# Products of the depthwise convolution on VectorE instead of GpSimd, and another order of the convolution and attention projections

## The chip, the cores and the metric

The kernel runs on all 8 cores of one Trainium2 chip. Each core computes 64 tokens of the prompt and one sample token; every core reads all the weights. The metric is the device time in microseconds of the slowest core for one execution; lower is better.

## The reference

One layer of a hybrid decoder (float32, D = 1024, 512 prompt tokens, 8 sample tokens), cut to what matters here:

```python
xn = rmsnorm(x, norm1_g)
q, k, v, glu, gates = split(xn @ w_in)
q, k = rmsnorm(q, q_norm_g), rmsnorm(k, k_norm_g)     # per head, 3 groups x 8 heads x 64
glu_a, glu_b = split(glu)
u = glu_a * sigmoid(glu_b)
# branch A: three dilated window attentions, combined by their softmax denominators
a = attention(q, k, v) @ w_attn_out
# branch B: causal depthwise convolution, 31 taps
c = silu(layernorm(causal_dwconv(u, conv_w) + conv_b)) @ w_conv_out
h = x + (sigmoid(g_a) * a + sigmoid(g_c) * c) @ w_o
y = h + square(relu(rmsnorm(h, norm2_g) @ w_ff1)) @ w_ff2
```

Outputs are y, the key and value window buffers and the last 30 rows of u.

## The kernel before, in words

**Chunks.** All weights pass through the core as 76 chunks of 128 x 2048 float32 (1 MB), in an order written out by hand (ORDER, lines 77 to 90). Chunks 0 to 5, 7 and 9 are the GLU projection (each gives 128 channels of u), 6, 8, 10, 12, 14 and 16 the queries (Q, two chunks for each of three groups), 11, 13, 15, 17, 19 and 21 to 27 keys and values (KV, 12 chunks), 18, 20 and 28 to 33 the gates, 34 to 39 the attention and convolution projections (ATTN and CONV), 40 to 43 w_o (MERGE), 44 to 75 the two MLP matrices. KV_AT lists the chunks of KV, KV_END is 27.

**Split operands.** All chunks but GLU are multiplied in two parts: ScalarE copies the raw chunk to w_high in the format float32r (split_high, line 731), VectorE subtracts that copy from the raw chunk, which gives w_low, the remainder (split_low, line 936), and TensorE multiplies x_high and x_low with w_high (lines 538, 539 for KV; 570, 571 for the rest) and x_high with w_low (lines 543, 575). There are three w_high and two w_low buffers. ScalarE runs three chunks ahead of TensorE and VectorE two.

**Raw buffers and loads.** SyncE issues all weight loads in chunk order (line 449). Four raw buffers are used in turn (raw_buffers, line 171); a load waits until the chunk that its buffer held is used up, which is the end of its w_low for a split chunk. Two more buffers open later, at the chunks in RAW_MORE: one over the products' memory, whose first load waits until all eight sums of the convolution are made, one over x_low. From chunk 4 on each of 25 loads is followed by one piece of the copy of the old key and value buffers from memory to memory.

**Order on each engine.** ScalarE and VectorE walk the chunks e = 0, 1, ...: first jobs(e), which waits for chunk e's matmuls and reads them, then split_high(e + 3) or split_low(e + 2), then later(e). Each engine works strictly in that order. Tables such as SCORES_AT, PROBS_AT, CONV_SUM_AT and CONV_ACT_AT say behind which chunk a job stands. TensorE does small jobs in the middle of a chunk (AMID) or behind it (BEHIND). Accumulators rotate through four PSUM banks in chunk order, so a chunk may wait until an older one has been read.

**Convolution.** For each of 8 channel tiles, u holds the GLU output. GpSimd waits for u and multiplies a window of 64 positions by 31 taps in two instructions, 16 even and 15 odd taps, 128 x 1024 and 128 x 960 elements (line 1192), into one of two product buffers; VectorE sums over the taps (line 1137), at the chunks in CONV_SUM_AT. GpSimd also scales the queries by their gain (line 1174) and makes the sample token's products (line 1195), all in one program order. Mean, variance, norm, sigmoid and product then follow at CONV_MEAN_AT, CONV_VAR_AT and CONV_ACT_AT; c_high and c_low (line 940) are one and two chunks behind the last.

**Around the query.** Behind the second chunk of each group ScalarE copies the query (q_tok) and squares it (q_sq, line 753), VectorE sums the squares per head (line 994). Behind the last, ScalarE takes the inverse root, VectorE multiplies q_tok by it (line 1091), TensorE transposes it behind chunks 17 (two groups) and 18, and VectorE copies it into q_blk (lines 1004, 1005), which the scores (line 692) need.

**Gates.** At ATTN and CONV chunks VectorE multiplies the projection by its gate (a_tok at line 1030, c_tok at 1064) and merge adds both (line 1071); TensorE transposes merged behind the chunks in MERGED_T_AT.

## Time and profile before

| | |
|---|---|
| median of 3 runs | 344.43 us (343.41 to 345.04) |
| the profiled execution | 344.51 us, span 342.7 us on its slowest core |
| spans of the 8 cores | 337.5 to 342.7 us |
| TensorE busy | 311.0 us (91%) |
| VectorE busy | 247.7 us (72%) |
| ScalarE busy | 202.9 us (59%) |
| GpSimd busy | 66.4 us (19%) |
| moved by DMA | 92.67 MB, mean 270 GB/s |

The span runs from the first to the last instruction of one core. A row of the profile begins with the engine's line in the kernel; PE is TensorE, DVE is VectorE, ACT is ScalarE, POOL is GpSimd, SPq is the queue of SyncE. Brackets behind a row of the timeline give the idle time in front of it and whose work ended it. PEclk is the granted clock as a share of full speed. Two instructions of an engine overlap a little, so starts lie closer together than durations say.

### The profile page before, as it was taken

The numbers are of one execution on the slowest core, as the hardware profiler recorded it, in microseconds if no ns is written. First come the engines' busy times: TensorE is split into PE (matmuls) and PEld (weight loads), VectorE is DVE, ScalarE is ACT, GpSimd is POOL, SyncE is SP. The second block draws the span as 40 slices with busy tenths as digits, with TensorE's granted clock in tenths as the row PEclk, the third lists the DMA queues.
The fourth block names the chain that finished last, engine by engine and source line by source line (L and its number), as shares of the span: only waits on it lengthen the run. The fifth ranks groups of instructions, "written<-read, shape, count | busy, mean of one in ns | idle before, by whom it ended". The sixth has DMA issues, their size and how long they took to land.

```text
span 342.7 us, 4750 instructions; the slowest of 8 cores (337.5 to 342.7 us)
## 1 busy us (share of the span) xinstructions
PE 311.0 (91%) x1839; PEld 236.2 (69%) x1839; DVE 247.7 (72%) x217; ACT 202.9 (59%) x237; POOL 66.4 (19%) x41
## 2 busy tenths in 40 slices
PE   1798779985859999999999999999999999999994
PEld 1697758873748998999999777555556655555552
DVE  1575797896697967436346576899788998787884
ACT  3233442632753647655546768687769977876860
POOL 2004177997391400100110100000000000000000
PEclk9999998998998999999999999999999999999999
DMA  6999998999976999998999999999999999999951
GB/s 162 314 340 319 264 298 237 235 277 256 285 252 225 230 179 247 284 164 199 267 155 211 272 211 330 309 337 337 353 310 304 318 347 348 338 350 347 338 236 33
DMA packets 16480, 92.67 MB, mean 270 GB/s; under 512 B 2278, under 2 KB 4519, under 8 KB 6474
## 3 DMA queue, kind: packets, MB, share of 16 engines
q1 hardware_dynamic: 14844, 89.47, 89.4%
q10 hardware_dynamic: 1102, 1.76, 2.3%
q0 software_dynamic: 512, 1.13, 1.0%
q8 instruction: 15, 0.25, 0.3%
q14 instruction: 7, 0.06, 0.1%
HBM read 91.22 MB, written 8.06 MB: 290 GB/s over the span
## 4 chain that ended last, share of the span: by engine, by line
PE 60%; DMA 17%; DVE 11%; ACT 4%; issue 3%; SPq 3%; ACTq 1%; DVEq 0%
PE ps L575 10%; PE ps L570 10%; PE ps L571 9%; DMA w_raw_x_low<-weights 8%; DVE w_low L936 7%; PE ps L543 6%; PE ps L538 6%; PE ps L539 5%; DMA w_raw<-weights 5%; PE ps L523 4%; DMA xn<-xt 4%; PE ps L630 2%; ACT w_high L731 2%; PE ps L692 2%; DVE xn L955 1%
## 5 line engine op out<-in xcount | busy, mean ns | idle before, releaser
L936 DVE TENSOR_TENSOR w_low<-w_raw,w_high 128x2048 fp32r<-128x2048 f32 x50 | 124.8, 2500 | 11.2 <-ACT w_high L731 8.5
L731 ACT ACTIVATE w_high<-w_raw 128x2048 fp32r<-128x2048 f32 x50 | 95.7, 1914 | 34.9 <-DMA w_raw<-weights 27.3
L1192 POOL TENSOR_TENSOR prod<-u,par 128x1024 f32<-128x1024 f32 (+1 forms) x16 | 45.6, 2882 | 39.9 <-DVE u L961 28.3
L538 PE MATMUL ps<-x_high,w_high 128*128 128x258 f32 x192 | 49.6, 294 | 0.9 <-ACT q_sq L753 0.9
L539 PE MATMUL ps<-x_low,w_high 128*128 128x258 f32 x192 | 48.0, 286 | 0.0
L538 PEld LDWEIGHTS ps<-x_high,w_high 128*128 128x128 f32 x192 | 37.1, 193 | 1.9 <-ACT q_sq L753 1.1
L539 PEld LDWEIGHTS ps<-x_low,w_high 128*128 128x128 f32 x192 | 37.1, 193 | 0.3
L523 PE MATMUL ps<-xn,w_raw 128*128 128x158 f32 x224 | 32.5, 303 | 2.8 <-ACT glu_sig L767 1.7
L523 PEld LDWEIGHTS ps<-xn,w_raw 128*128 128x128 f32 x224 | 31.2, 193 | 3.8 <-issue 3.5
L543 PE MATMUL ps<-x_high,w_low 128*128 128x258 f32 x192 | 27.9, 289 | 5.2 <-DVE w_low L936 5.2
L543 PEld LDWEIGHTS ps<-x_high,w_low 128*128 128x128 f32 x192 | 25.3, 194 | 5.6 <-DVE w_low L936 5.6
L570 PE MATMUL ps<-w_high,h_high 128*65 128x512 f32 x64 | 25.5, 398 | 0.5 <-DVE h_low L940 0.5
L570 PE MATMUL ps<-w_high,hid_high 128*65 128x512 f32 x64 | 25.2, 393 | 0.0
L571 PE MATMUL ps<-w_high,hid_low 128*65 128x512 f32 x64 | 25.1, 393 | 0.0
L571 PE MATMUL ps<-w_high,h_low 128*65 128x512 f32 x64 | 25.1, 393 | 0.0
L936 DVE TENSOR_TENSOR w_low<-w_raw_products,w_high 128x2048 fp32r<-128x2048 f32 x10 | 22.9, 2288 | 1.9 <-ACT w_high L731 1.6
L570 PE MATMUL ps<-w_high,x_high 128*65 128x512 f32 x56 | 22.9, 409 | 0.1
L571 PE MATMUL ps<-w_high,x_low 128*65 128x512 f32 x56 | 22.1, 394 | 0.0
L731 ACT ACTIVATE w_high<-w_raw_products 128x2048 fp32r<-128x2048 f32 x10 | 19.1, 1914 | 3.0 <-DMA w_raw_products<-weights 1.5
L936 DVE TENSOR_TENSOR w_low<-w_raw_x_low,w_high 128x2048 fp32r<-128x2048 f32 x8 | 18.3, 2282 | 1.5 <-ACT w_high L731 1.2
L575 PE MATMUL ps<-w_low,x_high 128*65 128x512 f32 x56 | 17.1, 430 | 2.2 <-DVE w_low L936 2.2
L789 ACT ACTIVATE sq<-ps 128x258 f32<-128x258 f32 x12 | 4.6, 385 | 24.2 <-PE ps L543 24.2
(170 smaller groups left out, 479.3 us busy)
## 6 DMA issues: line engine op xcount, KB each, us to landing
w_raw<-weights SPq DMA_DIRECT2D x57, 1024.0 KB, 11.9
w_raw_products<-weights SPq DMA_DIRECT2D x10, 1024.0 KB, 12.3
w_raw_x_low<-weights SPq DMA_DIRECT2D x8, 1024.0 KB, 10.6
xn<-xt SPq DMA_DIRECT2D x4, 516.0 KB, 10.0
k_copy<-cache_k SPq DMA_DIRECT2D x8, 256.0 KB, 14.4
v_copy<-cache_v SPq DMA_DIRECT2D x8, 256.0 KB, 24.1
k_copy<-cache_k SPq DMA_DIRECT2D x4, 255.5 KB, 9.2
v_copy<-cache_v SPq DMA_DIRECT2D x4, 255.5 KB, 15.8
```

The lines of the kernel that those rows point to most:

```text
L523: mm = pe.matmul(acc(GLU, n, tile)[:, 0:GLU_N], w[:, k, tile, :], x, start=k == 0, stop=k == KT - 1)
L538: pe.matmul(out, w_high[:, k, tile, :], x_high[:, x_set, k, :], start=k == 0, stop=False)
L539: pe.matmul(out, w_high[:, k, tile, :], x_low[:, x_set, k, :], start=False, stop=False)
L543: mm = pe.matmul(out, w_low[:, k, tile, :], x_high[:, x_set, k, :], start=False, stop=k == KT - 1)
L570: pe.matmul(out, rows_high[:, k0 + k, :], w_high[:, k, :], start=first and k == 0, stop=False)
L571: pe.matmul(out, rows_low[:, k0 + k, :], w_high[:, k, :], start=False, stop=False)
L575: mm = pe.matmul(out, rows_high[:, k0 + k, :], w_low[:, k, :], start=False, stop=last and k == 3)
L630: mm = pe.matmul(out[:, 0:P], v_tok[:, i % 2, n // 2, n % 2, :], probs_t[:, n * P:(n + 1) * P], start=n == 0, stop=n == 2 * G - 1)
L692: mm = pe.matmul(scores_ps[:, g * KEYS:(g + 1) * KEYS], q_blk[:, g, p, :], k_feat[:, p % 2, g, 0:KEYS], start=True, stop=True)
L731: act.activation(high[s % HIGH][:, :], raw[b][:, :], ACT.Copy).then_inc(high_done, 1)
L936: dve.tensor_tensor(low[s % LOW][:, :], raw[RAW_BUFFER[c][0]][:, :], high[s % HIGH][:, :].bitcast(F32), ALU.subtract).then_inc(low_done, 1)
L1192: pool.tensor_tensor(prods[n % 2][:, :, t0:t0 + taps], windows(u[:, n, u0:u0 + OWN], taps), by_tap, ALU.mult).then_inc(prod_done, 1)
```

## The change

The convolution's products move from GpSimd to VectorE, directly in front of each sum, into one product buffer. The eight products and sums stand behind chunks 6, 8, 10, 12, 13, 15, 17 and 19 instead of the sums alone behind 4, 5, 7, 8, 9, 11, 12 and 13. The first additional raw buffer opens at load 25 instead of 21. GpSimd keeps the gain of the queries and the sample token's products. ScalarE's wait for the last sum ahead of v_feat of the third KV chunk goes, as the second product buffer, which lay over that memory, is no more. In ORDER, CONV 0,0, CONV 0,1 and CONV 1,0 go ahead of ATTN 0, then CONV 1,1 and ATTN 1; the weights are laid out in memory by ORDER, so their loads follow. The convolution's activation is one chunk earlier, and the gating and merging follow the new order.

```diff
--- before.py
+++ after.py
@@ -81,7 +81,7 @@
 for _j in range(PAIRS * G):
     ORDER += [(KV, _j, 0)] + _between[_j + 3:_j + 4]
 ORDER += [(GATE, n, half) for n in range(1, 4) for half in range(2)]
-ORDER += [(ATTN, 0, 0), (ATTN, 1, 0), (CONV, 0, 0), (CONV, 0, 1), (CONV, 1, 0), (CONV, 1, 1)]
+ORDER += [(CONV, 0, 0), (CONV, 0, 1), (CONV, 1, 0), (ATTN, 0, 0), (CONV, 1, 1), (ATTN, 1, 0)]
 ORDER += [(MERGE, 0, 0), (MERGE, 1, 0), (MERGE, 0, 1), (MERGE, 1, 1)]
 ORDER += [(FF1, n, half) for half in range(2) for n in range(3)] + [(FF1, 3, 0), (FF1, 3, 1)]
 for _n in range(4, 8):
@@ -123,7 +123,7 @@
 SCORES_AT = [KV_AT[4], KV_AT[7], KV_AT[10], KV_END + 1]
 PROBS_AT = [KV_AT[5], KV_AT[8], KV_AT[11], KV_END + 3]
 PV_AT = [s + 1 for s in PROBS_AT]
-CONV_MEAN_AT, CONV_VAR_AT, CONV_ACT_AT = KV_AT[7], KV_AT[9], KV_END + 4
+CONV_MEAN_AT, CONV_VAR_AT, CONV_ACT_AT = KV_AT[7], KV_AT[9], KV_END + 3
 BEHIND[CONV_MEAN_AT] += [("c_mean", 0)]
 BEHIND[CONV_VAR_AT] += [("c_var", 0)]
 for _p in range(PAIRS):
@@ -137,7 +137,7 @@
 BEHIND[S_PV_AT + 1] += [("s_pv", 2)]
 AMID[S_PV_AT + 2] += [("s_pv", 3)]
 GATE_AT = S_SCORES_AT + 1
-MERGED_T_AT = (AT[CONV, 1, 0], AT[MERGE, 0, 0])
+MERGED_T_AT = (AT[CONV, 1, 1], AT[MERGE, 0, 0])
 BEHIND[MERGED_T_AT[0]] += [("merged_t", 0)]
 BEHIND[MERGED_T_AT[1]] += [("merged_t", 1)]
 FF0 = AT[FF1, 0, 0]
@@ -158,14 +158,14 @@
 
 
 COPY_AT = 4
-CONV_SUM_AT = [4, 5, 7, 8, 9, 11, 12, 13]
+CONV_SUM_AT = [6, 8, 10, 12, 13, 15, 17, 19]
 assert len(set(CONV_SUM_AT)) == KT
 S_CONV_AT = KV_AT[5]
 
 
 RAW, HIGH, LOW = 4, 3, 2
 
-RAW_MORE = (21, 31)
+RAW_MORE = (25, 31)
 
 
 def raw_buffers():
@@ -268,7 +268,7 @@
         U0 = at
         u, at = place("u", [P, KT, GLU_N], F32, at)
         PROD0 = at
-        prod_0, at = place("prod_0", [P, OWN, CW], F32, at)
+        prod, at = place("prod", [P, OWN, CW], F32, at)
         at = PROD0 + 2 * 4 * D
         s_prod, at = place("s_prod", [P, KT, CW], F32, at)
         LN_N = 96
@@ -282,9 +282,6 @@
         c_sq, at2 = place("c_sq", [P, KT * ROWS + LN_N - ROWS], F32, U0)
         c_act, at2 = place("c_act", [P, KT, ROWS], F32, at2)
         assert at2 <= PROD0
-        prod_1, at2 = place("prod_1", [P, OWN, CW], F32, XN_END - 4 * OWN * CW)
-        prods = (prod_0, prod_1)
-        assert at2 <= XN_END
 
         k_feat, at2 = place("k_feat", [P, 2, G, XC], F32, XN0)
         v_feat, at2 = place("v_feat", [P, 2, G, XC], F32, at2)
@@ -791,9 +788,6 @@
 
                         act.wait_ge(kv_stored[p - 2], 32)
                         act.wait_ge(kv_new_done, 2 * (p - 1))
-                    if j == 2:
-
-                        act.wait_ge(conv_sum, KT)
                     act.activation(v_feat[:, p % 2, g, :], acc(KV, j, 1)[:, 0:XC], ACT.Copy).then_inc(v_done, 1)
                 if e in PROBS_AT:
                     p = PROBS_AT.index(e)
@@ -1024,13 +1018,16 @@
                 if e == S_SCORES_AT:
                     wait_aux(dve, ("s_scores", 0))
                     dve.tensor_reduce(one(S_MIN, HEADS), aux(("s_scores", 0))[0:HEADS, 0:S_ALL + G], AX.X, ALU.min).then_inc(s_min, 1)
+                if kind == CONV and half == 1:
+                    gate_conv(n)
                 if kind == ATTN:
                     dve.wait_ge(*gate_ready(0, n))
                     cols = slice(n * HALF, (n + 1) * HALF)
                     dve.tensor_tensor(a_tok[:, cols], acc(ATTN, n)[0:ROWS, :], gates[n][:, 0, :], ALU.mult).then_inc(a_gated, 1)
-                if kind == CONV and half == 1:
-                    gate_conv(n)
-                    merge(n)
+                    if n == 0:
+                        merge(0)
+                if e == AT[ATTN, 1, 0]:
+                    merge(1)
                 for i in range(2):
                     cols = slice(i * HALF, (i + 1) * HALF)
                     if e == AT[MERGE, i, 1]:
@@ -1133,8 +1130,17 @@
                     left_over(attn_low[:, :, :], attn[:, :, :], attn_high[:, :, :], attn_low_done)
                 if e in CONV_SUM_AT:
                     t = CONV_SUM_AT.index(e)
+                    if t == 0:
+                        dve.wait_ge(par_in, 16)
+                    dve.wait_ge(u_done, t + 1)
+                    if t:
+                        dve.wait_ge(conv_sum, t)
+                    for t0, taps, u0 in ((0, EVEN_TAPS, ODD_N), (EVEN_TAPS, ODD_TAPS, 0)):
+                        by_tap = chan[:, t, t0:t0 + taps].unsqueeze(1).broadcast_to([P, OWN, taps])
+                        dve.tensor_tensor(prod[:, :, t0:t0 + taps], windows(u[:, t, u0:u0 + OWN], taps), by_tap,
+                                          ALU.mult).then_inc(prod_done, 1)
                     dve.wait_ge(prod_done, 2 * (t + 1))
-                    dve.tensor_reduce(c_tiles[:, t, 0:OWN], prods[t % 2][:, :, :], AX.X, ALU.add).then_inc(conv_sum, 1)
+                    dve.tensor_reduce(c_tiles[:, t, 0:OWN], prod[:, :, :], AX.X, ALU.add).then_inc(conv_sum, 1)
                 if e == S_CONV_AT:
                     dve.wait_ge(s_prod_done, 1)
                     dve.tensor_reduce(c_tiles[:, :, OWN:ROWS], s_prod[:, :, :], AX.X, ALU.add).then_inc(conv_sum, 1)
@@ -1174,23 +1180,9 @@
                 pool.tensor_tensor(rows, rows, by_head, ALU.mult).then_inc(q_gained, 1)
 
             pool.wait_ge(par_in, 16)
-            for n in range(KT):
-
-                pool.wait_ge(u_done, n + 1)
-                if n == 1:
-
-                    pool.wait_ge(x_low_done, 1)
-                if n >= 2:
-                    pool.wait_ge(conv_sum, n - 1)
-                if n == KT - 1:
-
-                    pool.wait_ge(gain_in, 16)
-                    pool.tensor_scalar(gain_q[:, :], gain_q[:, :], -1.0 / E ** 0.5, None, ALU.mult).then_inc(gain_done, 1)
-                    query_gain(0)
-                for t0, taps, u0 in ((0, EVEN_TAPS, ODD_N), (EVEN_TAPS, ODD_TAPS, 0)):
-                    by_tap = chan[:, n, t0:t0 + taps].unsqueeze(1).broadcast_to([P, OWN, taps])
-                    pool.tensor_tensor(prods[n % 2][:, :, t0:t0 + taps], windows(u[:, n, u0:u0 + OWN], taps), by_tap,
-                                       ALU.mult).then_inc(prod_done, 1)
+            pool.wait_ge(gain_in, 16)
+            pool.tensor_scalar(gain_q[:, :], gain_q[:, :], -1.0 / E ** 0.5, None, ALU.mult).then_inc(gain_done, 1)
+            query_gain(0)
             pool.wait_ge(u_new, 1)
             pool.tensor_tensor(s_prod[:, :, :], taps_in, chan[:, :, 0:CW], ALU.mult).then_inc(s_prod_done, 1)
             for g in range(1, G):
```

## Rows read from the trace of the kernel before

**Rows 1.** Windows view of stretches, all engines (columns in the first line):
```profile
core 5: us, PE busy (x) PEld busy (x) DVE busy (x) ACT busy (x) POOL busy (x), PEclk, DMA share, GB/s
80.00:100.00 20.00, 14.56 (x88) 12.06 (x88) 14.56 (x7) 12.83 (x17) 12.04 (x6) 0.91 0.96 281
...
91.07:137.25 46.18, 42.07 (x287) 36.87 (x286) 38.44 (x39) 25.94 (x36) 16.32 (x10) 0.96 0.88 231
...
120.00:200.00 80.00, 80.00 (x626) 73.65 (x624) 43.32 (x58) 46.92 (x72) 6.49 (x8) 1.00 0.98 221
286.00:332.00 46.00, 45.74 (x209) 26.59 (x208) 36.55 (x21) 34.66 (x26) 0.00 (x0) 1.00 0.96 341
```

**Rows 2.** Timeline of TensorE: start us, us, line, operation; in brackets the wait before:
```profile
38.20 2.39 PE L523 MATMUL ps<-xn,w_raw 128*128 128x158 f32 x16 [1.11 <-DVE u L961]
...
51.04 1.60 PE L575 MATMUL ps<-w_low,x_high 128*65 128x512 f32 x4 [2.15 <-DVE w_low L936]
...
82.83 1.20 PE L609 MATMUL ps<-sq,cst 128*128 128x258 f32 x2 [4.22 <-ACT sq L789]
...
102.41 1.88 PE L543 MATMUL ps<-x_high,w_low 128*128 128x258 f32 x8 [4.11 <-DVE w_low L936]
```

**Rows 3.** Timelines of VectorE and GpSimd where both run:
```profile
17.45 3.27 DVE L955 SCALAR_TENSOR_TENSOR xn<-xn,gain,rstd 128x258 f32<-128x258 f32 x8 [2.35 <-ACT rstd L737]
...
30.68 7.15 DVE L955 SCALAR_TENSOR_TENSOR xn<-xn,gain,rstd 128x258 f32<-128x258 f32 x8
...
46.91 4.08 DVE L936 TENSOR_TENSOR w_low<-w_raw,w_high 128x2048 fp32r<-128x2048 f32 x1
...
95.99 6.37 DVE L936 TENSOR_TENSOR w_low<-w_raw,w_high 128x2048 fp32r<-128x2048 f32 x1
...
95.82 4.39 POOL L1192 TENSOR_TENSOR prod<-u,par 128x1024 f32<-128x1024 f32 x2
```

**Rows 4.** Groups of VectorE and GpSimd, shapes kept apart: xcount, busy us, mean ns:
```profile
L936 DVE TENSOR_TENSOR w_low<-w_raw,w_high 128x2048 fp32r<-128x2048 f32 x50 | 124.8, 2500 | 11.2 <-ACT w_high L731 8.5 <-PE ps L543 2.1 <-PE ps L575 0.3
...
L1137 DVE TENSOR_REDUCE c_all<-prod 128x64 f32<-128x1984 f32 x8 | 17.7, 2209 | 0.4 <-POOL prod L1192 0.4
...
L1174 POOL TENSOR_TENSOR q_tok<-q_tok,gain_q 65x512 f32<-65x512 f32 x3 | 3.8, 1282 | 8.2 <-ACT q_tok L753 8.1
```

**Rows 5.** Chain and ScalarE timeline around the load of chunk 14:
```profile
67.92 17.83 DMA w_raw<-weights
...
85.77 1.91 ACT L731 ACTIVATE w_high<-w_raw 128x2048 fp32r<-128x2048 f32 x1 [2.81 <-DMA w_raw<-weights]
...
89.15 0.59 ACT L753 ACTIVATE q_sq<-ps 65x512 f32<-65x512 f32 x1
```

**Rows 6.** VectorE and TensorE at both ends of the queue:
```profile
91.07 0.67 DVE L994 TENSOR_REDUCE stat<-q_sq 65x8 f32<-65x512 f32 x1
...
115.62 1.88 DVE L1091 TENSOR_TENSOR q_tok<-q_tok,stat 65x512 f32<-65x512 f32 x3
...
134.96 2.29 DVE L936 TENSOR_TENSOR w_low<-w_raw,w_high 128x2048 fp32r<-128x2048 f32 x1
...
140.29 1.12 PE L543 MATMUL ps<-x_high,w_low 128*128 128x258 f32 x8
```

**Rows 7.** TensorE and VectorE at the head of the attention projection:
```profile
216.35 0.44 PE L570 MATMUL ps<-w_high,attn_high 128*65 128x512 f32 x1 [0.39 <-DVE attn_low L940]
...
218.41 0.69 DVE L940 TENSOR_TENSOR c_low<-c_act,c_high 128x520 fp32r<-128x520 f32 x1
```

**Rows 8.** Load of chunk 25: issue, time to landing, its w_high; then TensorE's scores:
```profile
125.79 0.34 SPq L449 DMA_DIRECT2D w_raw<-weights  x1
...
w_raw<-weights SPq DMA_DIRECT2D x1, 1024.0 KB, 19.3
...
145.53 1.92 ACT L731 ACTIVATE w_high<-w_raw 128x2048 fp32r<-128x2048 f32 x1
...
154.33 1.49 PE L692 MATMUL ps<-k_feat,q_blk 128*128 128x256 f32 x6
```

## The prediction

> **What bounds the kernel now.** I read the stretches first. From 120 to 200 us TensorE is busy for 80.00 of 80.00 us at full granted clock, and from 286 to 332 it loses little; from 80 to 100 it works 14.56 of 20 us and its clock is 0.91 [rows 1]. So time is to be won ahead of about 104 us, and it stays won only if nothing behind it (the loads above all) was waiting its turn. TensorE's timeline names the losses: 1.11 us for VectorE's u, 2.15 and 4.11 for w_low, 4.22 for ScalarE's squares, and matmuls at half clock behind the longer ones: eight take 1.88 us at 102.41 and 1.12 at 140.29 [rows 2, 6].
>
> Then the two vector engines side by side. The eight xn instructions of the first set take 3.27 us, those of the second 7.15, while GpSimd makes the first products. A w_low takes 2.29 us alone, 4.08 beside a product and 6.37 at 95.99, where GpSimd runs two products from 95.82 to 100.21: it starts its own 2.3 us when both are through [rows 3, 6]. The sum of products on VectorE, with one input, is 2.21 us throughout [rows 4]. So two-input work on VectorE doesn't run slower beside GpSimd, it stands still. The Trainium skill (SBUF — State Buffer, section "Summary: rules for kernel authors") has this as a lock held for a whole instruction by a VectorE operation with two SBUF inputs or a GpSimd operation that reads SBUF.
>
> **What the change takes away.** The lock costs VectorE 7.15 - 3.27 = 3.9 us at xn and 50 x (2.50 - 2.29) = 10.5 in w_low [rows 3, 4], 14 in all. GpSimd's own 45 us of products weren't on the path; they only held the lock.
>
> **What it adds.** Eight times two products of 1024 and 960 elements on VectorE. No row shows them. Near rows: w_low has two SBUF inputs and 2048 elements in 2.29 us, so the pair is one w_low plus one fixed start; GpSimd's slower 4.39 for a pair is the other end [rows 3, 6]. I take 2.3, as the engine and the kind of input are w_low's; below it nothing is to be had. With the sum of 2.21 and its waits that is **4.5 us** for a convolution chunk (up to 6.6), all in VectorE's order behind the w_low of two chunks ahead, and in front of the next chunk's w_low. What is queued there is w_low, k_feat, the query's norms.
>
> **Front, up to the query's second norm sum (91.07 us).** xn of the second set is ready 3.9 earlier; TensorE keeps its 1.11 and the gap after it, about 2 us. The first w_low (46.91) then starts near 42.4 and takes 2.3: done at 44.7 and not 51.0, so the wait of 2.15 goes, the four matmuls behind it take 0.9 and not 1.60, and chunk 6 ends 2 + 2.15 + 0.7, about 4.8 earlier [rows 2, 3]. A raw buffer is loaded again when the w_low of the chunk four before is done (or, for a GLU chunk, its matmuls). So load 10 goes at 44.7 and not at 51.0; its w_high, the query's first squares behind it on ScalarE and w_low 10 behind those on VectorE follow some 4 to 6 us earlier, with the convolution of chunk 6 (52.3 to 56.8) in a gap that VectorE has there. Load 14 waits for w_low 10: issued at 67.92, it goes at about 62.6 (5.3 earlier; loads 11 and 12 about 6). It took 17.83 us, queue included [rows 5]; I take it to land 5.7 earlier, at 80.0. ScalarE's w_high (85.77) waits for that load, and behind it stand rstd and the query's squares, which end at 89.74, 4.0 after the landing [rows 5]. VectorE's norm sum can then start at **84.0 and not 91.07**; no convolution chunk stands at chunk 11. TensorE's 4.22 is the same load and goes too, though it now stands some 3 us at chunk 11, whose w_low is behind the convolution of chunk 8.
>
> **The queue behind it.** From here VectorE never rests. From 91.07 to the end of w_low 22 (134.96 + 2.29 = 137.25) it is busy 38.44 of 46.18 us, two sums included [rows 1, 6]. Changed: 38.4 - 4.1 (lock at 95.99) - 4.3 (two sums) + 5 x 4.5 (the chunks at 12, 13, 15, 17, 19) = 52.5, and 0.5 of waits: **53.0**. From 84.0 it ends at 137.0. TensorE reached that point at 140.29 [rows 6], so it is 3.3 us earlier; the rest of chunk 22 needs its time as before. In between TensorE waits: some 1 to 2 us for w_low 15 and 16, about 5 for the query's transposes at chunk 17 (q_tok stands behind the convolution of chunk 15 and ends near 112.5, TensorE is there at 107.5). The 4.11 wait is replaced, not removed. Behind chunk 22 TensorE didn't wait and the lead stays.
>
> **GpSimd's rest.** It still scales the queries, 1.28 us each, and makes s_prod [rows 4]. With VectorE full of two-input products, each can hold it once: 0 to 2.6 us for the two in the queue; I take 0.8. By the Trainium skill's rule (SBUF — State Buffer, the same section) the lock that helps here also speaks against the change: the new products are two-input work, and if GpSimd took the lock first both times, the sum would come out 1.8 us worse, at 343.4.
>
> **Order.** c_low was ready at 218.41 + 0.69, behind attn_low. Moved one chunk ahead, sigmoid and product are done by 210 and c_low by 215.5, while TensorE arrives at 215.97 and waited 0.39 for attn_low [rows 7]. Gain 0.4; the end where VectorE's wait for the sigmoid spills over is a loss of 0.5. The gates, merges, the table load and the transposes of merged stay at their chunks; 0.7 us of c_tok moves ahead of m_low, beside ScalarE's m_high: nothing.
>
> **Fifth buffer.** It opens at load 25 and not 21, and waits for the last sum, 134.7. Load 25 went at 125.79 [rows 8]. Loads 17 to 21 go earlier, so the queue is short by then; I cost it at nothing; what hides it is the 7 us from its issue to the time when ScalarE comes to its w_high, and without that cover it is the second rival.
>
> **The end.** Loads are issued by w_low, so they move with the lead.
>
> **Sum.** 3.3 + 0.4 - 0.8 = 2.9 us off the profiled execution's 344.5 (span 342.7), **341.6**; the median of the three runs, 344.43, is the same number. About 0.5% (1.7 us) is what a measurement tells from no change.
>
> **Rivals.**
> - *The queue without the head start (slower).* If load 14 doesn't land earlier, because memory and not the issue paces it (17.83 us for one load speaks for it), the 53.0 us start at 91.07 and end at 144.1, 3.8 after 140.29: 344.5 + 3.8 + 0.8 - 0.4 = **348.7**. Point of decision: a norm sum later than 87.3, or products of over 5.2 us a chunk. Against it: the loads ahead of it go 6 us earlier too. 0.20.
> - *Waits shift, the time stays.* Load 14 lands only 2 to 4 us early, or load 25 takes its old 19.3 us from 134.7: it lands at 154.0, w_high, rstd and k_feat of chunk 22 follow by 157.3, and TensorE, done with the scores (155.7 before, 152.4 now), stands 4.9: **346.6** [rows 8]. Between them, near 344. 0.22.
> - *More of the head start comes through.* At the rate of a free queue load 14 lands at 76; the queue ends at 133.2 and the lead is 7: **338**. 0.13.
> - *My forecast*, lead 2 to 5: 0.45.
>
> **Numbers.** Faster by over 0.5% (under 342.7): nearly all of the forecast's case and the last rival, 0.57. Within 0.5%: 0.23. Slower: 0.20. The range takes the cases from the last rival's edge, 337.5, to where two in ten are left at both ends, 347.5.
>
> **What would show it.** Right: every w_low at 2.29 and xn at 3.3 for eight; products of 1.1 to 1.25 us; the first w_low near 42.4; w_high 14 near 80; the second norm sum near 84; w_low 22 ending near 137; TensorE standing about 5 us for the query's transposes; no wait at chunk 34. VectorE's busy time 247.7 - 14 + 18.4, about 251. Wrong: the norm sum after 87; products over 1.5 us; ScalarE waiting for load 25 over 2 us; w_low 22 as before with TensorE waiting for it.

## The result and the profile after

The changed kernel takes a median of 346.92 us (344.70 to 354.30, 21 runs); the kernel before, measured with it, 343.29 us (341.66 to 355.50, 21 runs). The ratio is **1.008, interval 1.0059 to 1.0102**: about 2.7 us slower. The ratio leaves out the executions in which the cores of one die ran longer at a lower granted clock; the medians keep them. The 346.92 lies inside the forecast's range, on the wrong side of the kernel before. The profiled execution took 345.29 us, its slowest core 343.5. It shows only 0.8 of the loss, as the stores behind the last y were done sooner in it than in the profile before; TensorE and VectorE end 2.03 us later.

The groups of VectorE first, shapes kept apart (columns as in [rows 4]):

```profile
L930 DVE TENSOR_TENSOR w_low<-w_raw,w_high 128x2048 fp32r<-128x2048 f32 x51 | 116.4, 2290 | 13.5 <-PE ps L572 6.8 <-ACT w_high L728 5.8 <-PE ps L540 0.5
...
L1143 DVE TENSOR_REDUCE c_all<-prod 128x64 f32<-128x1984 f32 x8 | 17.8, 2221 | 0.3
L1140 DVE TENSOR_TENSOR prod<-u,par 128x1024 f32<-128x1024 f32 x8 | 9.7, 1217 | 0.0
L1140 DVE TENSOR_TENSOR prod<-u,par 128x960 f32<-128x960 f32 x8 | 9.2, 1149 | 0.0
```

The lock is gone: w_low has a mean of 2.29 us where it had 2.50 [rows 4]. The products cost 1.22 + 1.15 = 2.37 us a chunk, the sum 2.22. VectorE is busy 250.4 us (before 247.7), GpSimd 16.5 (66.4). Each of these is what was forecast. So where did the time go? VectorE's timeline at the places that the prediction named ("norm sum" is the query's second one from here on, "attention copy" the first pair's):

```profile
31.62 3.27 DVE L949 SCALAR_TENSOR_TENSOR xn<-xn,gain,rstd 128x258 f32<-128x258 f32 x8
...
44.66 2.28 DVE L930 TENSOR_TENSOR w_low<-w_raw,w_high 128x2048 fp32r<-128x2048 f32 x1
...
53.72 2.29 DVE L930 TENSOR_TENSOR w_low<-w_raw,w_high 128x2048 fp32r<-128x2048 f32 x1 [6.54 <-PE ps L572]
55.93 2.29 DVE L1140 TENSOR_TENSOR prod<-u,par 128x1024 f32<-128x1024 f32 x2
...
89.20 0.68 DVE L988 TENSOR_REDUCE stat<-q_sq 65x8 f32<-65x512 f32 x1 [0.82 <-ACT q_sq L750]
...
140.21 4.48 DVE L930 TENSOR_TENSOR w_low<-w_raw,w_high 128x2048 fp32r<-128x2048 f32 x2
...
148.75 0.47 DVE L1013 COPY attn<-ps 64x64 f32<-64x64 f32 x2 [1.73 <-PE ps L627]
```

Eight xn take 3.27 us and not 7.15. The first w_low starts 2.2 us earlier than in [rows 3], where 4.5 were forecast: between its two x_high ScalarE issues five transfers, and from the start of one to that of the next it needed 5.3 us (34.92 to 40.26), before 3.4 (37.86 to 41.28). The norm sum, at 91.07 in [rows 6], should have stood at 84.0; it stands at **89.20**. From there to the end of w_low 22 (the second of the two at 140.21, through at about 142.4, where TensorE's wait ends below) it is 53.2 us. The forecast for that stretch was 53.0. The copy of the first pair's attention, the first point behind it where VectorE waits for TensorE, was at 146.39 in the kernel before; at 148.75 it is 2.36 us late. The copies of the second and third pair are 2.36 and 2.35 late (175.08 and 197.06, before 172.72 and 194.71), and the last one of y 2.03 (340.27 and 338.24). So the whole loss is made ahead of 143 us.

These are places on one core, and the eight cores of a profile lie 6 to 7 us apart there. By the median of the eight, the norm sum moved from 88.13 to 85.36, 2.8 us earlier, and the attention copy from 143.69 to 145.75, 2.1 later; the stretch between them grew from 55.8 us to 59.9. The shape is the same: a lead of 2 to 3 us where 7.1 were forecast, and a queue that costs over 4.

What the norm sum stood behind is in ScalarE's timeline (w_high of chunks 12, 13 and 14, then the query's squares; compare [rows 5]):

```profile
72.54 1.92 ACT L728 ACTIVATE w_high<-w_raw 128x2048 fp32r<-128x2048 f32 x1 [2.37 <-DMA w_raw<-weights]
79.08 1.91 ACT L728 ACTIVATE w_high<-w_raw 128x2048 fp32r<-128x2048 f32 x1 [4.62 <-DMA w_raw<-weights]
...
85.14 1.91 ACT L728 ACTIVATE w_high<-w_raw 128x2048 fp32r<-128x2048 f32 x1 [3.60 <-DMA w_raw<-weights]
...
88.51 0.59 ACT L750 ACTIVATE q_sq<-ps 65x512 f32<-65x512 f32 x1
```

Three chunks in a row wait 2.37, 4.62 and 3.60 us for their load. Two loads then, each with its issue and its time to landing. Load 10:

```profile
46.97 0.34 SPq L446 DMA_DIRECT2D w_raw<-weights  x1
...
w_raw<-weights SPq DMA_DIRECT2D x1, 1024.0 KB, 13.0
```

and the same one in the kernel before:

```profile
51.01 0.34 SPq L449 DMA_DIRECT2D w_raw<-weights  x1
...
w_raw<-weights SPq DMA_DIRECT2D x1, 1024.0 KB, 8.6
```

The change issues it 4.04 us earlier, as forecast (4 to 6), and it lands at 59.97 where it landed at 59.61. Loads 11 to 14 aren't even issued earlier (58.63, 59.57, 66.88 and 67.93; before 58.67, 59.60, 66.94 and 67.92), and load 14 lands after 17.2 us, at 85.1, where it landed at 85.75. So of the norm sum's 1.87 us the load gives 0.6; the rest is one sum of products that no longer stands in front of it. TensorE shows why the issues stay:

```profile
48.58 0.61 PE L598 MATMUL ps<-cst,cache_rows 128*128 128x128 f32 x3 [3.53 <-DMA cache_rows<-cache_k]
...
73.06 1.10 PE L540 MATMUL ps<-x_high,w_low 128*128 128x258 f32 x7 [1.54 <-DVE w_low L930]
...
81.41 0.67 PE L606 MATMUL ps<-sq,cst 128*128 128x258 f32 x2 [2.38 <-ACT sq L786]
...
89.15 0.39 PE L535 MATMUL ps<-x_high,w_high 128*128 128x258 f32 x1 [3.03 <-ACT q_sq L750]
...
117.33 0.45 PE L581 MATMUL ps<-cst,q_tok 65*128 65x65 f32 x4 [4.50 <-DVE q_tok L1088]
...
142.55 1.22 PE L540 MATMUL ps<-x_high,w_low 128*128 128x258 f32 x8 [0.21 <-DVE w_low L930]
...
218.15 0.39 PE L567 MATMUL ps<-w_high,c_high 128*65 128x512 f32 x1
```

The 2.15 us for w_low at 51.04 [rows 2] went, and **3.53 us for the rows of the old key buffer** stand in its place, 48.58. Its three pieces, 640 KB, are issued by ScalarE behind the second xn, which the lock no longer holds up: from 34.93 on and not from 37.87. The last of them needed 12.7 us to its landing; before, 7.3. Load 7, issued at 35.93 beside them, took 11.7 us (before 6.9, issued at 34.97). So the pieces went earlier, and came later. Behind that wait the granted clock is 0.60 (48.58 to 52.40 us), and eight matmuls of chunk 6 take 0.63 us each where they took 0.40; the chunk ends at 53.5, 1.0 later than before, where 4.8 earlier was forecast. The windows say the same:

```profile
core 5: us, PE busy (x) PEld busy (x) DVE busy (x) ACT busy (x) POOL busy (x), PEclk, DMA share, GB/s
30.00:50.00 20.00, 15.36 (x107) 14.17 (x106) 11.57 (x17) 8.28 (x11) 0.00 (x0) 0.98 0.99 282
50.00:70.00 20.00, 20.00 (x113) 15.41 (x112) 13.77 (x10) 9.63 (x11) 1.97 (x2) 0.93 0.94 276
70.00:90.00 20.00, 13.05 (x92) 11.14 (x91) 13.42 (x13) 8.57 (x12) 1.97 (x2) 1.00 0.98 269
89.20:142.40 53.20, 48.04 (x320) 41.86 (x320) 52.23 (x51) 29.31 (x40) 4.51 (x5) 0.94 0.79 220
140.00:205.00 65.00, 64.79 (x507) 59.00 (x506) 36.07 (x48) 37.31 (x60) 6.49 (x8) 1.00 0.90 231
286.00:332.00 46.00, 45.55 (x210) 26.75 (x209) 36.38 (x20) 33.47 (x27) 0.00 (x0) 1.00 1.00 347
```

From 30 to 90 us the DMA engines are busy 94 to 99% of the time, at 269 to 282 GB/s. Over those 60 us it is 276 GB/s, against 265 before, 4% more bytes. From 89.20 VectorE is busy 52.23 of 53.20 us, which is the queue; there DMA falls to 0.79 (0.90 before in the same window), since loads now wait for w_low. The last row answers to the last of [rows 1] and is unchanged.

Of the waits, the query's transposes took 4.50 at 117.33 (forecast about 5); the wait at chunk 34 [rows 7] is gone (218.15). Load 25 was issued at 140.32, after SyncE had waited 8.1 us for the last sum, and landed in 9.0; its w_high waited 1.3 us for it.

### The profile page after: what moved, and what is told of

The parts are those of the page before. It is cut to its first block, busy times and chain, and to the rows that moved or that the text cites. A ratio compares the mean times of both kernels' runs of the same rounds, so it can differ in the third digit from the quotient of the medians.

```text
span 343.5 us, 4751 instructions; the slowest of 8 cores (336.9 to 343.5 us)
## 1 busy us (share of the span) xinstructions
PE 310.0 (90%) x1839; PEld 235.2 (68%) x1839; DVE 250.4 (73%) x233; ACT 202.8 (59%) x237; POOL 16.5 (5%) x25
## 4 chain that ended last, share of the span: by engine, by line
PE 50%; DMA 8%; DVE 5%; issue 2%; ACT 1%; DVEq 0%; ACTq 0%
PE ps L572 9%; PE ps L567 9%; PE ps L568 9%; DMA w_raw<-weights 8%; PE ps L540 5%; DVE w_low L930 4%; PE ps L535 4%; PE ps L536 4%; PE ps L627 2%; PE ps L689 2%; PE ps L606 1%; PE ps L619 1%; PE ps L581 1%; PE ps L642 1%; PE ps L664 1%
## 5 line engine op out<-in xcount | busy, mean ns | idle before, releaser
L930 DVE TENSOR_TENSOR w_low<-w_raw,w_high 128x2048 fp32r<-128x2048 f32 x51 | 116.4, 2290 | 13.5 <-PE ps L572 6.8
L728 ACT ACTIVATE w_high<-w_raw 128x2048 fp32r<-128x2048 f32 x51 | 97.5, 1913 | 30.9 <-DMA w_raw<-weights 25.3
L520 PEld LDWEIGHTS ps<-xn,w_raw 128*128 128x128 f32 x224 | 30.5, 189 | 2.2 <-issue 1.5
L567 PE MATMUL ps<-w_high,x_high 128*65 128x512 f32 x56 | 24.5, 438 | 0.0
L568 PE MATMUL ps<-w_high,x_low 128*65 128x512 f32 x56 | 23.6, 422 | 0.0
L930 DVE TENSOR_TENSOR w_low<-w_raw_products,w_high 128x2048 fp32r<-128x2048 f32 x9 | 20.6, 2289 | 1.5 <-ACT w_high L728 1.4
L732 ACT ACTIVATE rstd<-ps,stat 128x258 f32<-128x258 f32 x14 | 6.7, 476 | 22.4 <-PE ps L606 15.5
L728 ACT ACTIVATE w_high<-w_raw_products 128x2048 fp32r<-128x2048 f32 x9 | 17.2, 1910 | 3.0 <-DMA w_raw_products<-weights 2.4
L1140 DVE TENSOR_TENSOR prod<-u,par 128x1024 f32<-128x1024 f32 (+1 forms) x16 | 18.3, 1183 | 0.0
L728 ACT ACTIVATE w_high<-w_raw_x_low 128x2048 fp32r<-128x2048 f32 x8 | 15.4, 1919 | 4.7 <-DMA w_raw_x_low<-weights 4.4
```

What stands on the lines that cost most here:

```text
L520: mm = pe.matmul(acc(GLU, n, tile)[:, 0:GLU_N], w[:, k, tile, :], x, start=k == 0, stop=k == KT - 1)
L567: pe.matmul(out, rows_high[:, k0 + k, :], w_high[:, k, :], start=first and k == 0, stop=False)
L568: pe.matmul(out, rows_low[:, k0 + k, :], w_high[:, k, :], start=False, stop=False)
L728: act.activation(high[s % HIGH][:, :], raw[b][:, :], ACT.Copy).then_inc(high_done, 1)
L930: dve.tensor_tensor(low[s % LOW][:, :], raw[RAW_BUFFER[c][0]][:, :], high[s % HIGH][:, :].bitcast(F32), ALU.subtract).then_inc(low_done, 1)
L1140: dve.tensor_tensor(prod[:, :, t0:t0 + taps], windows(u[:, t, u0:u0 + OWN], taps), by_tap, ALU.mult).then_inc(prod_done, 1)
```

## The experiments

Two theories. **Bandwidth:** ahead of the norm sum the core is paced by DMA, so VectorE's time there is nearly free, in both directions, and everything added behind the norm sum is paid in full. **Order of issue:** the head start is real, and was lost to one misplaced transfer (the key buffer's rows) or to the order of the chunks; put that right and the forecast holds. Three chips were used. On them the kernel before took 350.29 us (sections 1 to 3), 349.82 (4, 6 and the second kernel of 7) and 348.22 (5 and the other two of 7), so ratios are compared. The rows shown are from the slowest core of each profile, which is another core each time; where a place decides something, the median of the eight cores is given with it, and all of these stand in a table behind section 7.

**1. The two parts of the change alone.** First the products, with ORDER, CONV_ACT_AT, MERGED_T_AT and the gating of before:

```diff
-ORDER += [(CONV, 0, 0), (CONV, 0, 1), (CONV, 1, 0), (ATTN, 0, 0), (CONV, 1, 1), (ATTN, 1, 0)]
+ORDER += [(ATTN, 0, 0), (ATTN, 1, 0), (CONV, 0, 0), (CONV, 0, 1), (CONV, 1, 0), (CONV, 1, 1)]
```

> The products move to VectorE as in the change, but order, activation and merges of the projections stay as before. Theory A (the front of the kernel is paced by DMA, so the freed lock brings nothing there, and VectorE's longer queue costs 2 us and more): ratio to before 1.006 to 1.011, the second norm sum near 89 us, no gain of 0.4 us at chunk 34. Rival B (the new order costs, through VectorE's 3.9 us wait for the convolution's sigmoid): 1.002 or less.

Measured 1.0108 (1.0039 to 1.0177), at the upper edge; norm sum at 91.42 and not near 89 (eight cores: 86.40), transposes waited for 4.49 us. On this chip four of the eight cores had no wait for the key buffer's rows, and the other four 0.6 to 3.3 us. Then the kernel before with the changed order:

> The kernel before with the new order of the projections alone. Theory A: 0.997 to 1.001, TensorE's 0.39 us wait at chunk 34 gone. Rival B: 1.005 or more.

Measured 0.9972 (0.9898 to 1.0046), and no wait at chunk 34. An interval from 0.9898 to 1.0046 shows no loss by the order and can't tell whether it gains its 0.4 us. Against this kernel, on the same chip, the products bring the norm sum from 89.00 to 86.40 and lengthen the stretch behind it from 55.8 us to 60.8 (eight cores), as in the change itself. The loss is the products'.

**2. No products at all.** GpSimd clears the product buffer once and the sums read that. This leaves out the products, so the convolution's part of y is not computed.

```diff
-                    for t0, taps, u0 in ((0, EVEN_TAPS, ODD_N), (EVEN_TAPS, ODD_TAPS, 0)):
...
-                    dve.wait_ge(prod_done, 2 * (t + 1))
+                    dve.wait_ge(prod_done, 1)
```

> The changed kernel without the convolution's products (the buffer is zeroed once and only summed), so neither the lock nor the 18 us of added work: what the lock was worth at most. Theory A: the second norm sum still at 88 us or later, because loads pace the front; TensorE's waits at 102 us and at the query's transposes go; 0.985 to 0.995. If the lock paced the front as I had it: the norm sum at 84 us or earlier and 0.98 or less.

Measured 0.9923 (0.9873 to 0.9972). ScalarE and VectorE of this kernel:

```profile
85.59 1.91 ACT L728 ACTIVATE w_high<-w_raw 128x2048 fp32r<-128x2048 f32 x1 [2.72 <-DMA w_raw<-weights]
```

```profile
89.65 0.68 DVE L988 TENSOR_REDUCE stat<-q_sq 65x8 f32<-65x512 f32 x1 [0.82 <-ACT q_sq L750]
```

With the lock gone and no products in its place, w_high 14 still waits for its load and the norm sum stands at 89.65. That row is the latest of the eight cores: their median is 85.00, which misses the 88 expected, and is 4.0 us ahead of the kernel with the order alone (89.00), on the same chip. So the lock was worth 4 us there and not the 7.1 of the forecast, and the three convolution chunks in front take back 1.4 (86.40). TensorE's wait for the transposes did not go, it shrank to 2.2 us. It is the queue behind it that is short: 54.6 us from the norm sum to the first attention copy (144.28), where the changed kernel needs 59.55 and the one before 55.3. So 14 us of lock taken away, with the order, are worth 0.8%; the products on VectorE cost the rest, 1.008 / 0.9923 = 1.6%, some 5.4 us (two chips; with section 1's kernel, on this chip, 1.9%).

**3. The key buffer's rows.** Their transposes two chunks later, CACHE_T_AT from [5, 6, 7, 8] to [7, 8, 9, 10]:

> The changed kernel with the transposes of the cached keys behind chunks 7 to 10 instead of 5 to 8. TensorE's 3.5 us wait behind chunk 5 goes. If that wait is the last thing that swallows the head start, chunks 6 and 7 end some 3 us earlier, loads 11 to 14 go 3 us earlier and the ratio to before is 0.998 to 1.002; if DMA bandwidth paces the loads in any case, load 14 lands where it does now (85 us) and the ratio stays 1.006 to 1.010.

Measured 1.0057 (1.0007 to 1.0108). The wait for cache_rows is gone, and further on stands this, while w_high 10 had waited 6.61 us for its load:

```profile
66.27 2.18 PE L520 MATMUL ps<-xn,w_raw 128*128 128x158 f32 x7 [3.79 <-ACT q_sq L750]
```

The stall moved on to load 10. The norm sum came at 86.81, ahead of the 87.3 that the prediction had as the point of decision, but ScalarE still waited 10.3 us for loads between 80 and 114, and the third norm sum stood at 113.88 (changed kernel 113.72). The ratio's interval holds the change's 1.008 and meets 0.998 to 1.002 only at its edge, so this transfer was where the stall showed and not its cause. That it costs nothing isn't shown: against section 1's kernel on this chip the norm sum is 2.5 us earlier (83.90) and the attention copy 1.3 (eight cores), with ratios whose intervals overlap.

**4. Bandwidth itself.** The copies of the old buffers start at chunk 18, not 4 (COPY_AT), in the changed kernel and in the one before:

> The changed kernel with the 25 pieces of the copy of old keys and values behind loads 18 to 42 instead of 4 to 28, so that they no longer share the DMA engines with the first loads. Theory A (bandwidth paces the front): load 14 lands at 82 us or earlier (85.1 in the changed kernel), the second norm sum starts at 86 us or earlier (89.2), and the time against the next kernel, which has the same copies, is the change's price without that limit. If issue order and not bandwidth holds load 14, it stays within 1 us.

> The kernel before with the copies behind loads 18 to 42. Theory A: its load 14 lands earlier too, TensorE's 4.2 us wait at chunk 12 shrinks below 2 us, and 0.985 to 0.998 against before. If it gains as much as the run above gains on the changed kernel (1.008), the head start from the lock is nil even with free DMA; if less, the lock had held it.

Measured 1.0465 (1.0400 to 1.0531) and 1.0519 (1.0461 to 1.0577). In front, the two:

```profile
77.70 1.91 ACT L728 ACTIVATE w_high<-w_raw 128x2048 fp32r<-128x2048 f32 x1 [0.68 <-DMA w_raw<-weights]
...
82.07 0.67 DVE L988 TENSOR_REDUCE stat<-q_sq 65x8 f32<-65x512 f32 x1
...
core 6: us, PE busy (x) PEld busy (x) DVE busy (x) ACT busy (x) POOL busy (x), PEclk, DMA share, GB/s
30.00:90.00 60.00, 53.89 (x354) 46.17 (x353) 46.14 (x43) 33.10 (x41) 6.38 (x4) 1.00 0.85 275
220.00:260.00 40.00, 24.11 (x100) 11.37 (x98) 20.90 (x16) 18.27 (x12) 0.00 (x0) 0.96 0.99 274
```

```profile
79.02 1.92 ACT L731 ACTIVATE w_high<-w_raw 128x2048 fp32r<-128x2048 f32 x1 [1.15 <-DMA w_raw<-weights]
...
86.34 0.67 DVE L994 TENSOR_REDUCE stat<-q_sq 65x8 f32<-65x512 f32 x1
```

With the copies away the same load wait all but disappears (0.68 us in front of w_high 14), and the changed kernel's norm sum is at 82.07, earlier than the 84.0 of the forecast. In the other kernel VectorE has no idle time in front of its norm sum: there the lock paces it. The two rows put the head start at 86.34 - 82.07 = 4.3 us, but core 6 has the latest norm sum but one of its profile. By the median of the eight cores the norm sum stands at 78.97 (77.5 to 82.5) against 86.47 (85.8 to 87.6): **a head start of 7.5 us, where it was 2.8 with the copies in place**, and 7.1 in the forecast. The stretch behind it costs 5.0 (60.6 against 55.5), and the attention copy comes 2.7 earlier (139.56 against 142.22), though on the two cores shown it comes later (142.89 and 141.77). The times agree with the eight cores: all five executions of the changed kernel (363.94 to 365.46) lie below all six of the other (365.47 to 368.22), medians 364.62 and 366.79. So with the same late copies the change is 0.6% or 2.2 us *faster*, near the 2.9 of the forecast. That shows what paced the front: what the lock gave back was taken by DMA traffic, of which the copies are the part that can be moved.

But the copies must go somewhere, and the 0.985 to 0.998 expected against the kernel before was missed by far. From 220 to 260 us the DMA engines are busy 99% at 274 GB/s, TensorE only 24.11 of 40 us, and 5% are lost.

**5. Where VectorE's time is free.** The products made twice, first those of tiles 0 to 2 (chunks 6, 8 and 10; 6.9 us more), then those of the other five (11.5 us more):

```diff
+                    for again in range(2 if t < 3 else 1):
+                        for t0, taps, u0 in ((0, EVEN_TAPS, ODD_N), (EVEN_TAPS, ODD_TAPS, 0)):
...
```

> The changed kernel with the products of the first three tiles (chunks 6, 8, 10) made twice: 6.9 us more on VectorE in the front. Theory A (DMA paces the front, VectorE has gaps there): at most 2 us of it shows, 1.008 to 1.014. If VectorE's load paced the front too: 1.024 or more.

> The changed kernel with the products of the last five tiles (chunks 12, 13, 15, 17, 19) made twice: 11.5 us more on VectorE. Theory A (the queue between the second norm sum and w_low 22 bounds TensorE): nearly all of it shows, 1.034 to 1.045, and the last of the added work ends 11 us later. If TensorE's own work bounds that stretch: 1.015 or less.

Measured **1.0071** (1.0043 to 1.0098) and **1.0452** (1.0414 to 1.0489). The change's own ratio is 1.008. So 6.9 us more ahead of the norm sum cost nothing that these two ratios, from two chips, can show, and by the profiles something: the norm sum stood at 91.61 and in the second kernel, which has the changed kernel's front, at 89.18 (eight cores: 90.23 and 87.83). Of the 6.9 us 2.4 reached it, a little more than the 2 expected. And 11.5 us behind it cost 1.0452 / 1.008 = 3.7%, 12.8 us, a little over one for one. In the second:

```profile
146.39 4.62 DVE L1145 TENSOR_TENSOR prod<-u,par 128x1024 f32<-128x1024 f32 x4
...
164.51 0.47 DVE L1013 COPY attn<-ps 64x64 f32<-64x64 f32 x2 [3.25 <-PE ps L627]
```

The norm sum there was at 89.18, as in the changed kernel, and the attention copy 15.8 us later than in it, by these rows and by the median of the eight cores. Both follow from the theory of bandwidth. If VectorE's load paced the front too, the first kernel would have measured 1.024 or more.

**6. The lock at xn alone.** In the kernel before, GpSimd waits for all 16 xn ahead of its first product:

```diff
             pool.wait_ge(par_in, 16)
+            pool.wait_ge(x_norm, 2 * KT)
```

> The kernel before, with GpSimd waiting until all xn are done before its first product, so that the lock can't hit xn (3.9 us). Theory A: xn takes 3.3 us, and the time stays, 0.997 to 1.003. If xn's lock had been on the path: 0.993 or less.

Measured 0.9994 (0.9961 to 1.0027). The eight xn take 3.26 us, and

```profile
51.16 0.96 PE L601 MATMUL ps<-cst,cache_rows 128*128 128x128 f32 x3 [7.34 <-DMA cache_rows<-cache_k]
...
92.69 0.67 DVE L994 TENSOR_REDUCE stat<-q_sq 65x8 f32<-65x512 f32 x1
```

By the Trainium skill (SBUF — State Buffer, section "Summary: rules for kernel authors"), of a VectorE operation with two SBUF inputs and a GpSimd operation that reads SBUF the second to issue waits until the first is through. The trace agrees once more, by moving GpSimd and nothing of VectorE: 3.9 us came off. None of it shows in the time. TensorE took it over as a wait of 7.34 us for the same rows of the key buffer (2.2 to 8.1 on the eight cores, where the kernel before had 0 to 2.8).

**7. Other chunks for the tiles.** First the tile at chunk 15, whose 4.6 us stand in front of the query's q_tok, goes behind it: CONV_SUM_AT [6, 8, 10, 12, 13, 17, 18, 19].

> The changed kernel with the convolution tiles of chunks 15 and 17 at 17 and 18, so that nothing stands between the query's last norm sum and its transposes; the number of tiles ahead of w_low 22 stays five. Theory A1 (VectorE's queue as a whole is the bound): TensorE's 4.5 us wait at the transposes goes but comes back at w_low 20 to 22, ratio to before 1.004 to 1.010. Theory A2 (that wait alone is the cost): 0.993 to 1.000.

Measured 1.0048 (1.0012 to 1.0084). TensorE:

```profile
113.39 0.44 PE L581 MATMUL ps<-cst,q_tok 65*128 65x65 f32 x4 [0.17 <-DVE q_tok L1088]
...
134.12 1.12 PE L540 MATMUL ps<-x_high,w_low 128*128 128x258 f32 x5 [2.17 <-DVE w_low L930]
```

The wait of 4.50 us at the transposes was a symptom. It went, down to 0.17, and 2.17 for w_low came 21 us later; from the norm sum (89.10) to the attention copy (148.26) it is 59.2 us, in the changed kernel 59.55. VectorE's queue is full, and the order within it matters little.

Then the tiles into VectorE's idle time ahead of the norm sum. Five tiles stand there and not three, the one at chunk 11 ahead of k_feat, where VectorE waits for rstd anyway; the buffer opens at load 23.

```diff
-CONV_SUM_AT = [6, 8, 10, 12, 13, 15, 17, 19]
+CONV_SUM_AT = [5, 6, 8, 10, 11, 12, 13, 17]
-RAW_MORE = (25, 31)
+RAW_MORE = (23, 31)
```

> The changed kernel with the eight convolution tiles at chunks 5, 6, 8, 10, 11 (ahead of k_feat), 12, 13 and 17: two more of them in gaps where VectorE idles, two fewer of them (9 us) between the query's second norm sum and its transposes; fifth raw buffer from load 23. Theory A: norm sum still near 89 us, TensorE's 4.5 us wait at chunk 17 gone, attention copy of the first pair near 144.5 us (146.4 before, 148.75 changed), 0.990 to 0.998. If not the queue but VectorE's total load or DMA is what costs: 1.004 or more.

Measured **0.9955** (0.9917 to 0.9993). Of the versions that compute everything it is the only one whose interval lies below 1: ahead of the kernel before by 0.45%, 1.6 us, and of the changed one, on another chip, by 1.2%. A lead of this size, the best of several placements and measured on one chip, is near what a measurement can tell from none. TensorE's waits, 30 to 240 us:

```profile
PE ps L520 <- ACT q_sq L750: 3.9, 1, 3.9
PE ps L540 <- DVE w_low L930: 3.1, 1, 3.1
PE ps L567 <- ACT w_high L728: 2.5, 1, 2.5
```

The wait for q_tok is not among them. On the slowest core the norm sum is at 92.10 and the attention copy at 148.03, later than expected; by the median of the eight cores they are at 89.11 and 144.56, as expected. From one to the other it is 55.9 us, about as long as in the kernel before (55.3). That is the part that pays.

Last, the same with COPY_AT 8 and not 4, so that a few loads ahead of the norm sum travel without a copy behind them:

> The version with the tiles in VectorE's gaps, and the copies behind loads 8 to 32 instead of 4 to 28. If some bandwidth can be freed in the front without a loss at the end: the second norm sum 2 us earlier and 0.988 to 0.994 against before. If the copies only move into the loads of the next stretch: 0.995 to 1.002.

Measured 1.0056 (1.0029 to 1.0083), which missed both ranges. The front gained more than expected: norm sum 84.74, attention copy 143.89, some 4.4 us earlier than in the first kernel of this section (148.26), on the same chip but with the tiles elsewhere. All of it was lost again behind 205 us (the first three rows are ScalarE's waits from 205 us on, the others windows of core 6, columns as above):

```profile
ACT w_high L728 <- DMA w_raw<-weights: 19.4, 19, 1.9
ACT w_high L728 <- DMA w_raw_x_low<-weights: 4.7, 5, 1.6
ACT w_high L728 <- DMA w_raw_products<-weights: 2.8, 3, 1.2
...
205.00:260.00 55.00, 51.93 (x240) 30.29 (x239) 45.97 (x39) 38.67 (x34) 0.58 (x1) 0.97 1.00 324
220.00:260.00 40.00, 36.93 (x160) 20.20 (x159) 33.61 (x27) 27.05 (x24) 0.00 (x0) 0.96 1.00 336
```

Here ScalarE waits 26.9 us for loads behind 205 us; in the kernel of 148.26, 19.6, and in the second kernel of this section, which differs in COPY_AT alone but ran on another chip, 16.2. TensorE is busy 51.93 us from 205 to 260 and was 54.01 and 54.07 in those two. A byte that doesn't travel in front travels later, and here the end had no room for it.

**The places by all eight cores.** Medians in us, from the same profiles; the last column is the median of each core's own stretch:

| kernel | chip | norm sum | attention copy | between |
|---|---|---|---|---|
| before | | 88.13 | 143.69 | 55.8 |
| changed | | 85.36 | 145.75 | 59.9 |
| 1: order alone | first | 89.00 | 144.77 | 55.8 |
| 1: products alone | first | 86.40 | 147.28 | 60.8 |
| 2: no products | first | 85.00 | 139.87 | 55.0 |
| 3: key rows later | first | 83.90 | 145.98 | 61.9 |
| 4: before, copies late | second | 86.47 | 142.22 | 55.5 |
| 4: changed, copies late | second | 78.97 | 139.56 | 60.6 |
| 5: products twice in front | third | 90.23 | 150.22 | 60.0 |
| 5: products twice behind | third | 87.83 | 161.55 | 74.5 |
| 6: before, lock off xn | second | 89.35 | 147.07 | 56.2 |
| 7: tile at 15 moved | third | 87.53 | 146.64 | 59.6 |
| 7: five tiles in front | second | 89.11 | 144.56 | 56.1 |
| 7: the same, copies later | third | 84.86 | 140.57 | 54.7 |

## Why the prediction was wrong

**Wrong, and the step that failed: "Front".** It moved the landing of each load along with its issue. The first to break this was load 10: it went 4.04 us earlier, within the forecast's 4 to 6, and landed at 59.97 where it had landed at 59.61. So the query's first squares, which the forecast had 4 to 6 us earlier, came at the same time, and load 14, taken to land 5.7 us earlier because it would be issued 5.3 earlier, was issued at the same time and landed 0.6 earlier (its w_high starts 1.5 earlier by the median of the eight cores). The prediction read 17.83 us of one load [rows 5] as its own duration, with the queue in it; its own rival read it as memory pacing the core, and had a chance of 0.20. The windows that showed DMA at 0.96 from 80 to 100 us [rows 1] were used for TensorE's clock alone. The norm sum moved 1.87 us (eight cores: 2.8), not 7.1. Experiment 4 shows the cause: with the copies out of the front the same change gives a head start of 7.5 us and a shorter time. Experiment 2 shows what the lock was worth with them in place and no products at all, 4.0 us; and of 6.9 us more of VectorE's work in front 2.4 arrived (experiment 5).

**Right: what the change takes away and what it adds.** w_low 2.29 throughout, xn 3.27 for eight, the pair of products 2.37 (forecast 2.3), the convolution chunk 4.6 (4.5), VectorE busy 250.4 (251).

**Right: "The queue behind it".** 53.2 us against 53.0, and the transposes' 4.50 against 5; TensorE's waits for w_low up to there come to 0.4 and not to 1 to 2. This is the step that named the true outcome: 53.2 us from 89.20 end at 142.4, and TensorE is there at 142.55, 2.3 behind the 140.29 of [rows 6].

**"GpSimd's rest"**, 0.8 us of held locks: w_low in the queue keeps to 2.3 us, and GpSimd's q_tok took 1.28 and 1.39 (before 1.28). Nothing to be seen; the term was too large.

**"Order"**: the wait of 0.39 is gone, as forecast; the second kernel of experiment 1 can't resolve it. The lag of 2.36 us at the attention copy and of 2.03 at the last y agree with such a gain, which is argued and not shown. **"Fifth buffer"**: costed at nothing, and landing in 9.0 us; its cover held but for 1.3 us of ScalarE's time. **"The end: loads move with the lead"** was right only as long as no bytes are put off; the last kernel of experiment 7 shows the other case.

**The rivals.** "The queue without the head start" came nearest, as to mechanism: on the profiled core the norm sum is later than 87.3, and the time is up. Its 348.7 took no head start at all; with the measured 1.87 us its sum is 344.5 + 3.8 - 1.87 + 0.8 - 0.4 = 346.8, and 346.0 without the term for GpSimd, against 345.29 profiled and a ratio that means 2.7 us. The 341.6 was missed by more than that ratio's interval, and the sign with it. "Waits shift" had a head start of part of the size, which is what eight cores show (2.8 us), and not load 25; its 346.6 is 341.6 + 4.9 = 346.5. "More of the head start" is out.

**Open.** The second xn starts between 29.5 and 32.2 us on the eight cores of both profiles (medians 30.69 before, 30.67 changed), and the norm sum spreads over 6 to 7 us. What sets the cores that far apart, with the same program, wasn't tried. Nor was the change without the copies at all, or its best placement on more than one chip.

## What to carry to other kernels

Before a transfer's landing is moved along with its issue, read the DMA share of its stretch. Here, at 0.94 to 0.99, an earlier issue mostly waited longer, and an engine's time ahead of such a transfer was cheap in both directions: 2.4 of 6.9 us of added work arrived, and with the lock gone and nothing in its place 4.0 us came through, of 7.5 without the copies. A gain that is lost this way isn't proof that the stall cost nothing: with less traffic beside it, it came back in full. Cost an engine's program as stretches between the points where another one paces it; work belongs in the stretches that wait anyway, and here the placement alone separates 1.008 from 0.9955 (on two chips). What is postponed in a kernel that ends bound by its loads must be costed at the end. And read a place in a profile on every core before it decides between two theories: the slowest core alone had put experiment 4's head start at 4.3 us and not 7.5.

## What I had not expected of the hardware

The last piece of the key buffer's rows took 7.3 us to its landing when the three were issued from 37.87, and 12.7 when they were issued 3 us earlier, beside a 1 MB load that went from 6.9 to 11.7 us. On these two cores an earlier issue gave less than nothing, and experiment 6 repeats it with the kernel before; on the chip of experiment 1 half of the cores had no such wait. Copies from memory to memory that move a small part of the bytes set when loads land: with them away w_high 14 starts at 77.70 and not 85.14, and bunched behind chunk 18 they hold the stretch from 220 to 260 us to 274 GB/s at a DMA share of 0.99, where the same share carried 331 to 336 GB/s in the kernels of experiment 7, which issue them earlier.
